# Gate chain beside the key and value projections, gate projections between delta head steps, delta round reordered

**Profiler page.** The page is one execution under the profiler, slowest core; times in us unless marked ns, Lnnn a source line. Parts: engine busy times, 40 slices in busy tenths (PEclk is TensorE's granted clock), DMA queues, the critical chain, the costliest instruction groups (busy, mean ns, idle before and its releaser), DMA issues.

```text
span 2610.5 us, 31472 instructions
## 1 busy us (share of the span) xinstructions
PE 2443.1 (94%) x12399; PEld 1993.4 (76%) x12399; DVE 817.2 (31%) x1600; ACT 525.6 (20%) x1293; POOL 193.9 (7%) x268
## 2 busy tenths in 40 slices
PE   5999999999986988899999999999999999678998
PEld 3788888854445888887888888788888868357887
DVE  4233310255204666525333201433310210641001
ACT  2111110222111344433111101211110111431001
POOL 1100000000003322100000000100000000100000
PEclk8999999999977999999999999999999999898999
DMA  7544552422110000024444624522252422013462
GB/s 265 203 167 148 180 163 78 122 67 79 51 49 1 1 1 1 1 81 145 145 161 160 205 70 122 198 92 81 85 162 65 131 81 97 1 64 113 145 179 63
DMA packets 277447, 275.53 MB, mean 106 GB/s; under 512 B 6505, under 2 KB 258019, under 8 KB 277219
## 3 DMA queue, kind: packets, MB, share of 16 engines
q1 hardware_dynamic: 256611, 198.60, 25.1%
q0 software_dynamic: 20736, 75.51, 8.2%
HBM read 273.04 MB, written 1.05 MB: 105 GB/s over the span
## 4 chain that ended last, share of the span: by engine, by line
PE 90%; DVE 5%; ACT 2%; issue 1%; DMA 1%; POOL 0%; SPq 0%; POOLq 0%; ACTq 0%; DVEq 0%
PE bank L709 31%; PE bank L854 17%; PE bank L604 13%; PE bank L874 6%; PE bank L900 3%; PE bank L999 2%; PE bank L582 2%; PE bank L676 2%; PE bank L1139 2%; PE bank L1006 2%; DMA mring<-in_w_mod 1%; PE bank L963 1%; PE bank L1013 1%; PE bank L920 1%; PE bank L971 1%
## 5 line engine op out<-in xcount | busy, mean ns | idle before, releaser
L854 PE MATMUL bank<-big,ring 128*128 128x256 f32 x2112 | 458.8, 379 | 0.0
L854 PEld LDWEIGHTS bank<-big,ring 128*128 128x128 f32 x2112 | 400.4, 190 | 53.9
L709 PE MATMUL bank<-hs,ring 128*128 128x256 f32 x1584 | 377.2, 382 | 1.5 <-ACT hs L1270 1.5
L709 PEld LDWEIGHTS bank<-hs,ring 128*128 128x128 f32 x1584 | 298.9, 191 | 52.0 <-issue 11.1
L604 PE MATMUL bank<-hs,ring 128*128 128x512 f32 (+2 forms) x656 | 266.0, 568 | 0.0
L709 PE MATMUL bank<-room,big 128*128 128x256 f32 x1056 | 251.0, 381 | 0.1
L604 PEld LDWEIGHTS bank<-hs,ring 128*128 128x128 f32 (+1 forms) x656 | 126.6, 194 | 135.4 <-issue 132.0
L709 PEld LDWEIGHTS bank<-room,big 128*128 128x128 f32 x1056 | 200.5, 191 | 28.0 <-DVE room L1715 1.0
L2093 DVE TENSOR_TENSOR room<-room 128x256 f32<-128x256 f32 x70 | 29.7, 425 | 518.8 <-ACT room L1542 518.8
L468 POOL DMA_DIRECT2D mring<-in_w_mod x144 | 76.2, 529 | 1084.9 <-PE bank L582 1008.0
L874 PE MATMUL bank<-hs,ring 128*128 128x256 f32 x704 | 153.8, 382 | 1.6 <-ACT hs L1270 1.6
(11 more groups left out here) (255 smaller groups left out, 2804.5 us busy)
## 6 DMA issues: line engine op xcount, KB each, us to landing
ring<-in_ffn_w_in SPq DMA_DIRECT2D x88, 1024.0 KB, 5.1
mring<-in_w_mod POOLq DMA_DIRECT2D x144, 512.0 KB, 5.6
ring<-in_ffn_w_out SPq DMA_DIRECT2D x44, 1408.0 KB, 7.0
ring<-in_gdn_w_in SPq DMA_DIRECT2D x16, 1024.0 KB, 5.5
ring<-in_diff_w_in SPq DMA_DIRECT2D x12, 1024.0 KB, 5.1
ring<-in_gdn_w_out SPq DMA_DIRECT2D x4, 1024.0 KB, 5.2
ring<-in_diff_w_out SPq DMA_DIRECT2D x4, 1024.0 KB, 5.3
cst<-in_consts SPq DMA_DIRECT2D x1, 1344.0 KB, 9.9
```

The costliest lines, as they stand in the source:

```text
L709: last = mm(bank[:, (g0 + b) % 4, 0:LAT], w[:, k, jj * P:(jj + 1) * P], rhs[:, k, :], start=start and k == 0, stop=(k == KC // 2 - 1), ski ...
L854: last = mm(bank[:, g % 4, 0:LAT], w[:, k, :], big[:, k, cols], start=(k == 0), stop=(k == FC - 1))
```

**Timings so far.**

| | us |
|---|---|
| median of 3 runs (lowest, highest) | 2602.12 (2601.51, 2608.85) |
| profiled execution, its own time | 2612.26 |
| span of its trace | 2610.5 |
| TensorE matmul busy | 2443.1 (94%) |
| VectorE busy | 817.2 (31%) |
| ScalarE busy | 525.6 (20%) |
| GpSimd busy | 193.9 (7%) |

**Reference program.**

```python
def gdn_project(x, w_in, conv_w, A_log, dt_bias):
    p = x @ w_in
    qkv, gate, a, b = jnp.split(p, [3 * D_MODEL, 4 * D_MODEL, 4 * D_MODEL + 2 * GDN_HEADS], axis=-1)
    qkv = jax.nn.silu(short_conv(qkv, conv_w))
    ...
    q = l2norm(q.reshape(B_, T, GDN_HEADS, GDN_DK)) * (GDN_DK ** -0.5)
    k = l2norm(k.reshape(B_, T, GDN_HEADS, GDN_DK))
    logdecay = -jnp.exp(A_log.astype(F32)) * jax.nn.softplus(a + dt_bias.astype(F32))
    beta = jax.nn.sigmoid(b)

def gdn_out(o, gate, o_gain, w_out, dtype):
    y = rmsnorm(o, o_gain) * jax.nn.silu(gate.astype(F32)).reshape(o.shape)
    return y.reshape(B_, T, D_MODEL).astype(dtype) @ w_out
```

**Modification.** The 32-row group runs after the query groups, and its chain is spread over the key chunks. The sums of squares follow the key and value groups, one unit of 128 channels each. The gate projections come last: four between the steps of head 0, four in halves in the round after it. The gate's SiLU is made of Exp, Ln, Exp on ScalarE and one VectorE multiply. In each round the spread of the decays comes before the first transposes on TensorE, the exponentials before the first copies on ScalarE, and the 8 x 8 solve before the last level's update on VectorE; the result of `spread_blocks` and the turned values have other banks. Some buffers swap places, since the layer's input `hs` is needed longer.

```diff
# TensorE
-                    for r in range(4):
-                        in_unit(3, r)
-                        for u in range(4 * r, 4 * r + 4):
-                            square_sums(u)
...
+                    for i in range(2):
+                        for q in range(KC):
+                            in_group(ua + 1 + 4 * i + q // 2, q % 2, ga + 1 + KC * i + q)
+                            square_sums(KC * i + q)
+                            if i == 0 and q == 1:
...
+                            if i == 0 and q == 5:
+                                pe.wait_ge(S["g_ready"], 1)
...
                     def spread_decays(n):
-                        if n:
-                            of("k_copied", n - 2, 1, 1) if n > 1 else None
-                            of("base_done", n - 1, 2, 2)
+                        if n == 1:
+                            of("intra_done", 0, 2, 2)
+                        if n > 1:
+                            of("k_copied", n - 2, 1, 1)
+                            of("v_scaled", n - 2, 1, 1)
...
                     def delta_round(n, g, h, f):
+                        if n is not None:
+                            spread_decays(n)
                         if g is not None:
                             first_turns(g)
-                        if n is not None:
-                            spread_decays(n)
                         for q in range(n_lev):
...
+                            if g == 0:
+                                late_gate(4 + q, 0)
...
                             if g is not None:
                                 level_y(g, q)
+                            if g == 0:
+                                late_gate(4 + q, 1)
...
+                    pe.wait_ge(S["g_fields"], 1)
+                    spread_decays(0)
+                    in_group(uz, 0, gz)
+                    gram_pair(0)
+                    in_group(uz, 1, gz + 1)
+                    in_group(uz + 1, 0, gz + 2)
+                    spread_blocks(0)
+                    in_group(uz + 1, 1, gz + 3)
                     pe.wait_ge(S["head_closed"], 1)
+                    pe.wait_ge(S["acc_freed"], gz + 3 + 5)
                     rounds(delta_round)
# ScalarE
+                    def gate_exp(i):
...
+                        steps.link(fn(gate_e[i % 2], bank[:, (2 + i % 2) if i > 3 else g % 4, :], ACT.Exp, scale=-1.0))
+                        steps.link(fn(gate_e[i % 2], gate_e[i % 2], ACT.Ln, bias=eps_col[:, 2:3]))
+                        fn(gate_e[i % 2], gate_e[i % 2], ACT.Exp, scale=-1.0).then_inc(S["gate_exp"], 1)
...
                     def delta_round(n, g, h, f):
+                        if n is not None:
+                            exp_sums(n)
                         if g is not None:
                             first_copies(g)
-                        if n is not None:
-                            exp_sums(n)
# VectorE
                         for q in range(n_lev):
+                            if n is not None and q == 0:
+                                subtract_sums(n)
+                                bound(n)
                             if h is not None and q:
                                 rest(h, q)
                             if g is not None:
                                 mask_p1(g, q)
-                            if n is not None and q == 0:
-                                subtract_sums(n)
-                                bound(n)
+                            if n is not None and q == 3:
+                                solve(n)
...
+                            if g == 0 and q < 3:
+                                gate_scale(4 + q)
...
                         if n is not None:
-                            solve(n)
                             place_base(n, h)
+                        if g == 0:
+                            gate_scale(7)
```

More of the change, by code:

```diff
@@ L275, in hybrid_backbone @@
         decay = [carve(2, TOK), carve(2, TOK)]
[L277 to L280, removed]
+        carve = Carver(flat_hs, KC * TOK)
+        yy_late, decay_late, qdec_late = carve(2, TOK), carve(2, TOK), carve(2, TOK)
+        ktok_late = carve(TOK)
         state = carve(2, P)
         r0 = carve(2, P)
+        carve = Carver(room, ROOM)
+        yy = [carve(2, TOK), yy_late]
+        tt_ = carve(2, TOK)
+        p1m = carve(2, TOK)
+        qdec = [carve(2, TOK), carve(2, TOK), qdec_late]
+        decay.append(decay_late)
+        ktok = [carve(TOK), ktok_late]
+        gate_e = [room[:, carve.at:carve.at + TOK], room[:, carve.at + TOK:carve.at + 2 * TOK]]
         vs = carve(2, P)
         vo = carve(2, P)
+        gate_t = room[:, carve.at:carve.at + 8 * NC * 2 * HEADS].rearrange("p (a b) -> p a b", a=8)
         o_tok = carve(TOK)
@@ L290, in hybrid_backbone @@
         root_o = carve(NC)
+        k_sum = carve(HEADS * NC)
+        k_inv = carve(HEADS * NC)
         LEFT = KC * 256
@@ L347, in head @@
                 return i if 0 <= i < HEADS else None
-            for i in range(HEADS + 3):
+            for i in range(1, HEADS + 3):
                 one_round(head(i), head(i - 1), head(i - 2), head(i - 3))
@@ L444, in _ @@
                     parts = [0, D, 2 * D, 3 * D] if kind == "gdn" else [D, 0, 2 * D]
+                    uo = u
                     for i, at in enumerate(parts):
                         for r in range(4):
[L447 to L451, removed]
+                            load(w_in, uo, uo, KC, 256, at + r * 256)
+                            uo += 1
+                        if kind == "gdn" and i == 0:
+                            load(w_in, uo, uo, KC, 4 * HEADS, 4 * D)
+                            uo += 1
                     for r in range(4):
@@ L520, in _ @@
             pool.wait_ge(S["head_closed"], 1)
+            delta_round(0, None, None, None)
             rounds(delta_round)
@@ L908, in _, with in_group @@
                 if kind == "gdn":
[L909 to L914, removed]
+                    def in_group(unit, jj, g):
+                        if jj == 0:
+                            unit_wait(unit, unit)
+                        group(g, g, slot(unit, KC, 256)[:, :, jj * P:(jj + 1) * P], lambda k: hs[:, k, :], starts=(jj == 0))
                     def square_sums(u):
@@ L919, in square_sums @@
                         for t in range(NC):
-                            last = mm(bank[:, 7, u * NC + t:u * NC + t + 1], qk_sq[u % 4][:, t * P:(t + 1) * P], ones[:, 0:1],
+                            last = mm(bank[:, 4, u * NC + t:u * NC + t + 1], qk_sq[u % 4][:, t * P:(t + 1) * P], ones[:, 0:1],
                                       start=True, stop=True)
                         last.then_inc(S["qk_summed"], 1)
-                    for r in (2, 3):
-                        in_unit(0, r)
-                    with pe.Fori(1, 3) as it:
-                        for r in range(4):
-                            in_unit(it, r)
@@ L929, in _ @@
-                    for r in range(4):
-                        in_unit(3, r)
-                        for u in range(4 * r, 4 * r + 4):
-                            square_sums(u)
-                    ua, ga = u0 + 16, g0 + 32
+                    for q in range(4, KC):
+                        in_group(u0 + q // 2, q % 2, g0 + q)
+                    ua, ga = u0 + 4, g0 + KC
                     unit_wait(ua, ua)
                     group(ga, ga, slot(ua, KC, 4 * HEADS), lambda k: hs[:, k, :], rows=4 * HEADS, starts=True)
-                    pe.wait_ge(S["acc_freed"], ga + 1 + 4)
@@ L939, in _ @@
-                    for t in range(NC):
-                        last = turn(bank[:, 4, t * 32:(t + 1) * 32], ab[0:32, t * P:(t + 1) * P], ident[0:32, 0:32])
-                    last.then_inc(S["ab_turned"], 1)
                     pe.wait_ge(S["consts_landed"], 32)
[L944 to L948, removed]
@@ L949, in _ @@
-                    mm(bank[:, 6, 0:64], ones, gate_t[:, 2, :], start=True, stop=True).then_inc(S["G_summed"], 1)
+                    for i in range(2):
[3 more added lines that the diff above has]
+                            if i == 0 and q == 1:
+                                pe.wait_ge(S["acc_freed"], ga + 1 + 4)
+                                for t in range(NC):
+                                    last = turn(bank[:, 7, t * 32:(t + 1) * 32], ab[0:32, t * P:(t + 1) * P], ident[0:32, 0:32])
+                                last.then_inc(S["ab_turned"], 1)
+                            if i == 0 and q == 5:
+                                pe.wait_ge(S["g_ready"], 1)
+                                for d in range(2):
+                                    mm(bank[:, 5, d * 32:(d + 1) * 32].rearrange("p (n h) -> p n h", n=NC), k_(f"incl{d}"),
+                                       gate_t[:, 2, :].rearrange("p (n h) -> p n h", n=NC)[:, :, d * HEADS:(d + 1) * HEADS],
+                                       start=True, stop=True)
```

(172 more changed lines are left out.)

44 lines of the change are left out of this document (12 added, 32 removed).

**Forecast.** The prediction took TensorE to set the pace in the delta net stage, with idle time and low clock to win back. Its terms summed as 2602 - 38 - 20 = 2544 us, with a range of 2518 to 2578 us.

**Effect.** Faster: a run takes 2.2% less time than it did.

The kernel after takes 2549.78 us (median of 4 runs, 2546.12 to 2552.70), the kernel before 2604.43 us beside it (2601.51 to 2608.85). The medians differ by 54.7 us (a ratio of 0.9790); the ratio on record is 0.9778 with a 95% interval of 0.9761 to 0.9796. The profiled execution took 2550.66 us, the span of its trace is 2549.0 us. From trace to trace the gain is 61.5 us, because the profiled execution of before (2612.26 us) lay above its median.

The account below looks back on a forecast made before the run.

Parts of the forecast that it names:

- the two mechanisms named: Delta net stage: filling TensorE's idle time around gates and head 0, 38 us, and reordering the steady rounds, net 20 us.
- The hole: Gates and first head, 760 to 860 us: at most 35 us idle plus about 17 us low clock; 38 us gained.
- 10 us of holes: Head 0: idle time of TensorE expected to remain while GpSimd and VectorE work through it, about 10 us.
- The rounds: Steady rounds: wait for placed base blocks and half clock nearly vanish, about 30 us, less new waits; net 20 us.
- the new waits on ScalarE: Rounds: first transposes' copies behind two exponentials, together with the spread's wait for scaled values, 1 to 2 us a round.
- The way to the other side: Key and value projections: 16 sums each trip the clock, about 5 us each or 80 us, near 2624 us; slower 0.04.
- The sum: Whole kernel: 38 us for the hole and 20 us for the rounds off 2602 us, giving 2544 us.

**Why the prediction was right.**

2544 us was forecast and 2549.8 us measured, inside the range, and the two mechanisms named are those that paid. The main cause is that TensorE stands still far less, and so runs far less at 1.2 GHz behind its stands, in two places of the DeltaNet stage. The kernel before had no matmul in 35 of the 100 us behind its gate projections, at a mean clock of 0.73; the kernel after, with the gate projections put into that hole, has none in 10.9 of 98 us, at 0.97. This hole of gate chain and head 0 is the first place: with the old order of the rounds left in, filling it alone took 2567.8 us against 2607.4 us before. The start of each round is the second: with only the rounds reordered the kernel took 2578.8 us against 2607.4 us. Measured so, the hole is worth 29 to 40 us and the order of the rounds 18 to 29 us, depending on which is done first. The traces show where the two overlap. Over rounds 2 to 10 the order is worth 21.2 us in the kernel before and 22.5 us in the kernel after; over head 0 and round 1, whose start belongs to both (a wait of 4.5 us in the kernel before), it is worth 6.6 us in the kernel before and nothing in the kernel after. What is left of the overlap is of the size by which the clock differs between executions.

Point by point:

- **The hole, 38 us forecast.** From the fifth query group to the start of round 2 the traces give 45.2 us: 13.4 for the chain, 17.1 for head 0, 2.7 for round 1 and 12.0 of clock in the projections. The forecast left 10 us of holes, and they are there: 10.9 us without a matmul in the 98 us between the value projections and round 2. The mis-sized term is the clock. The forecast counted low clock only inside the hole and behind the rounds' waits, and named the clock of 0.84 beside the sums of squares only as a threat. That clock was itself a loss to be won back: two gate groups behind a burst of 32 one-column matmuls took 16.7 us in place of 13.9.
- **That clock is no fixed sum.** In an execution with the projection code of before and only the rounds reordered, the projections were 10.0 us shorter. So of the 12.0 us, between 2 and 12 belong to the change, by execution.
- **The rounds, 20 us forecast.** TensorE was to lose its wait for the placed base blocks and the half clock behind it. The traces give 23.2 us over rounds 2 to 10, and putting the old order back into the kernel after cost 18.0 us by medians and 21.6 us in the trace of the stage. The wait of 3.5 us a round vanished, the 16 matmuls behind it went from 3.5 to 2.0 us, and the new waits on ScalarE are 0.8 and 0.4 us, 1.2 us a round where 1 to 2 were forecast.
- **The way to the other side, 2624 us.** Each of the 16 sums of squares was to trip the clock. It did not come about: the short bursts of 0.95 us are followed by groups of 7.1 us, and the windows of the key and value projections are at 1.00. With the sums taken in bursts of 32 matmuls, two of four bursts were followed by half clock, and the kernel took 2555.7 us. The forecast gave no reason why the short bursts should pass; that they did is shown, why is not.
- **The sum.** 38 + 20 = 58 us forecast; 68.4 us came about in the stage. In the profiled execution 6.8 us of it went again to a lower clock in the attention behind it, in code that had not changed. With the projections as fast as in the execution with only the rounds reordered, the stage would have gained 58.4 us: 35.2 for the hole and 23.2 for the rounds. From median to median it is 54.7 us. That the sum fits so closely is in part luck, since the clock in the projections and in the attention, in no term of it, moves an execution by up to 10 us.

The Trainium skill, "TensorE: Matmul & The Clock Gate", section "HAM oscillation — how this bites in real kernels", describes a loop in which every wait lets the array fall back to the half clock, so that each tile pays the wait and a slow start. The rounds show this: 3.5 us of waiting and 1.5 us of slow matmuls behind it, both gone with the wait. The same page of the Trainium skill, section "Part 1: The HAM clock gate", says that the activity window runs freely, so that one kernel has different numbers of slow matmuls from run to run. Two traces of the same projection code fit that: it took 227.0 and 217.0 us.

**What to carry to other kernels.**

A wait of TensorE can cost its length and then half clock behind it, here 3.5 us and 1.5 us at the start of a round, while the 16 matmuls behind a wait of 0.8 us ran at full clock (2.05 us); price both when work is moved into it. Independent matmul work that stands ahead of a latency-bound chain (here the gate projections, 13.7 us of the stage) is worth more between the chain's steps, less the waits that its own evacuation adds on the other engines. Where one engine runs several phases in order, look at which instruction ends the round's last wait: here one solve and one group of matmuls moved by a few places paid 18 to 29 us, not far from the 29 to 40 us of the larger rebuild.

**What the runs showed of the hardware.**

Bursts of 32 matmuls with one column, with TensorE never idle, were followed by half clock in all four cases of the kernel before (16.9, 16.7 and 16.5 us for the next 32 matmuls in place of 13.9, and 9.4 us for the 16 of the 32-row group in place of 6.9). With only the rounds reordered, and in the kernel after with its sums put into bursts of 32, it was two of four cases each. None of the 16 bursts of 8 in the trace of after was followed by half clock; one of them, with the group behind it:

```profile
640.16 0.95 PE L923 MATMUL bank<-cst,room 128*128 128x1 f32 x8
640.97 7.11 PE L609 MATMUL bank<-hs,ring 128*128 128x512 f32 x16
```

A busy share of 20.00 of 20 us therefore says nothing about the clock beside it: before has it at 0.84, after at 1.00. And the clock makes executions of unchanged code differ: by 10 us in the projections, between the trace of before and that with only the rounds reordered, and by 6.8 us in the attention, between those of before and after. A gain of that size in one trace is no proof.
